# A triangular inverse on 64x64 blocks, rewritten on 32x32 diagonal blocks with one corner product

**Profile.** One profiled execution on the slowest core, in us unless ns is written; L12 is line 12 of the kernel. 1 busy time (PEld: TensorE's weight loads), 2 busy tenths in 40 slices (PEclk: granted clock), 3 DMA queues, 4 the chain that ended last, 5 costly groups with the idle time before them and its releaser, 6 DMA issues.

```text
span 2639.0 us, 58393 instructions
## 1 busy us (share of the span) xinstructions
PE 2560.3 (97%) x23356; PEld 2402.8 (91%) x23356; DVE 1588.5 (60%) x2802; ACT 1122.9 (43%) x1514; POOL 62.8 (2%) x59
## 2 busy tenths in 40 slices
PE   5999999999999999998999999999999999999997
PEld 4988888888888888887899999999999999999996
DVE  5667777776776677775444556655444444445665
ACT  3544555555444445554333333444324324323333
POOL 0000000000000000000000000000000000000000
PEclk8999999999999999999999999999999999999999
DMA  5543334334343434343466765565655655655653
GB/s 158 154 113 93 105 94 108 98 96 109 96 112 96 112 91 108 91 110 82 135 184 185 219 189 159 161 169 163 173 161 159 174 160 160 174 159 161 168 145 97
DMA packets 699658, 361.60 MB, mean 137 GB/s; under 512 B 43905, under 2 KB 698531, under 8 KB 698659
## 3 DMA queue, kind: packets, MB, share of 16 engines
q1 hardware_dynamic: 699598, 360.76, 50.3%
HBM read 346.13 MB, written 14.59 MB: 137 GB/s over the span
## 4 chain that ended last, share of the span: by engine, by line
PE 90%; DVE 5%; DMA 2%; ACT 1%; issue 1%; SPq 0%; DVEq 0%; ACTq 0%
PE bank L615 89%; DVE sd L1678 1%; PE bank L644 1%; DVE yc L1352 1%; DMA raw<-w_in 1%; DVE wl L1690 1%; DVE nrm L1352 0%; DVE bv L1352 0%; DMA gb_scratch<-gat 0%; DVE wl L1346 0%; ACT ysq L1169 0%; DVE sd L1355 0%; DMA ga_scratch<-gat 0%; DMA nsq<-ga_scratch 0%; ACT sd L1172 0%
## 5 line engine op out<-in xcount | busy, mean ns | idle before, releaser
L615 PE MATMUL bank<-xh,wh 128*128 128x288 f32 (+1 forms) x3136 | 1001.5, 319 | 15.9 <-DVE xl L1349 8.8
L615 PE MATMUL bank<-xh,wl 128*128 128x288 f32 (+1 forms) x3136 | 931.0, 297 | 1.4 <-issue 1.4
L615 PE MATMUL bank<-xl,wh 128*128 128x288 f32 (+1 forms) x3136 | 931.4, 297 | 0.0
L615 PEld LDWEIGHTS bank<-xh,wh 128*128 128x128 f32 x3136 | 592.7, 189 | 55.2 <-issue 13.6
L1346 DVE TENSOR_TENSOR wl<-raw,wh 128x2048 fp32r<-128x2048 f32 x206 | 472.0, 2291 | 233.8 <-ACT wh L1040 233.8
L615 PEld LDWEIGHTS bank<-xl,wh 128*128 128x128 f32 x3136 | 594.2, 189 | 6.0
L615 PEld LDWEIGHTS bank<-xh,wl 128*128 128x128 f32 x3136 | 593.5, 189 | 1.6 <-issue 1.6
L615 PE MATMUL bank<-sbh,wl 128*128 128x288 f32 x1792 | 532.1, 297 | 0.0
L615 PE MATMUL bank<-sbh,wh 128*128 128x288 f32 x1792 | 529.4, 295 | 1.6 <-DVE wl L1346 1.6
L615 PE MATMUL bank<-sbl,wh 128*128 128x288 f32 x1792 | 529.9, 296 | 0.0
L1040 ACT ACTIVATE wh<-raw 128x2048 fp32r<-128x2048 f32 x206 | 392.7, 1906 | 285.4 <-PE bank L615 276.2
(11 more groups left out here) (276 smaller groups left out, 2457.6 us busy)
## 6 DMA issues: line engine op xcount, KB each, us to landing
raw<-w_in SPq DMA_DIRECT2D x116, 1024.0 KB, 5.6
raw<-w_up SPq DMA_DIRECT2D x64, 1024.0 KB, 6.3
raw<-w_down SPq DMA_DIRECT2D x64, 1024.0 KB, 5.9
raw<-w_rg_o SPq DMA_DIRECT2D x16, 1024.0 KB, 6.0
raw<-w_rw_o SPq DMA_DIRECT2D x16, 1024.0 KB, 6.0
raw<-w_o SPq DMA_DIRECT2D x16, 1024.0 KB, 5.9
raw<-w_ple_gate SPq DMA_DIRECT2D x16, 1024.0 KB, 6.0
s<-state_rwkv SPq DMA_DIRECT2D x32, 128.0 KB, 4.0
```

Source lines behind the costliest of these rows:

```text
L615: return pe.matmul(out, lhsT, rhs, start=start, stop=stop, skip_group_check=True)
```

**Starting point.**

- time, median of 3 runs: 2641.2 us (2640.57 to 2642.54)
- the profiled execution's time: 2640.9 us
- its span: 2639.0 us
- TensorE matmul busy: 2560.3 us, 97%
- TensorE weight load busy: 2402.8 us, 91%
- VectorE busy: 1588.5 us, 60%
- ScalarE busy: 1122.9 us, 43%
- DMA: 137 GB/s over the span

**Task.**

```python
def step(S, inp):
    r_t, k_t, v_t, w_t, kk_t, b_t = inp
    sa = jnp.einsum('bhij,bhj->bhi', S, -kk_t)
    S = (S * w_t[:, :, None, :] + sa[..., None] * b_t[:, :, None, :]
         + v_t[..., None] * k_t[:, :, None, :])
    y = jnp.einsum('bhij,bhj->bhi', S, r_t)
    return S, y
```

**Modification.** The doublings up to size 32 (the first in `pairwise`, then levels 1 to 4) act inside 32x32 diagonal blocks only. These blocks are stored compactly: 128 rows are four row tiles of 32, and each of the four q takes 32 columns. A matmul of a level then reads 32 rows and writes 32 rows, and there are twice as many of them. The last level makes the corner between two 32x32 blocks by one product with the upper off-diagonal part of `ab`, and a multiplication with the identity moves the second block's inverse into the right columns. `pairwise` makes the diagonal 32x32 blocks and the corner by matmuls of their own. The diff, cut to its core:

```diff
@@ -60,7 +60,11 @@
 
 
 (C_ID, C_BD, C_ONE, C_AM, C_LM, C_SAM, C_SEYE, C_SYE, C_SEQ, C_SQT, C_ID2, C_END) = np.cumsum(
-    [0, 128, 128, 128, 4 * 64, 6 * 64, 128, 64, 32, 256, 8, 64]).tolist()
+    [0, 128, 128, 128, 4 * 64, 8 * 32, 128, 64, 32, 256, 8, 64]).tolist()
+
+
+BLK = 32
+C_FIRST, C_EYE, C_UP = C_LM + 5 * BLK, C_LM + 6 * BLK, C_LM + 7 * BLK
 
 
 def constants():
@@ -77,8 +81,12 @@
 
     i, j = i % CHUNK, np.arange(CHUNK)[None, :]
     c[:, C_AM:C_AM + 4 * CHUNK] = np.concatenate([half(j, i, 1), i <= j, i < j, i <= j], 1)
-    for l in range(6):
-        c[:, C_LM + l * CHUNK:C_LM + (l + 1) * CHUNK] = half(i, j, 2 ** l)
+    bi, bj = i % BLK, np.arange(BLK)[None, :]
+    for l in range(5):
+        c[:, C_LM + l * BLK:C_LM + (l + 1) * BLK] = half(bi, bj, 2 ** l)
+    c[:, C_FIRST:C_FIRST + BLK] = half(bj, bi, 1)
+    c[:, C_EYE:C_EYE + BLK] = bi == bj
+    c[:, C_UP] = (i < BLK)[:, 0]
     row, t = np.arange(P)[:, None], np.arange(SAMP)[None, :]
     s, first = row % SAMP, row // SAMP % 2 == 0
     own = s % NB == t % NB
@@ -223,10 +231,10 @@
 
             both = mb("both", [P, 9 * 4 * CHUNK])
             ams = both[:, 0:16 * CHUNK].rearrange("p (q t) -> p q t", q=4)
-            am = both[:, 16 * CHUNK:].rearrange("p (l q t) -> p l q t", l=5, q=4)
-            ab, yy = mb("ab", [P, 4, CHUNK]), mb("yy", [P, 4, CHUNK])
-            inv = mb("inv", [P, 8 * CHUNK])
-            tt, tn = (inv[:, k * 256:(k + 1) * 256].rearrange("p (q t) -> p q t", q=4) for k in range(2))
+            am = both[:, 16 * CHUNK:16 * CHUNK + 16 * BLK].rearrange("p (l q t) -> p l q t", l=4, q=4)
+            ab, yy = mb("ab", [P, 4, CHUNK]), mb("yy", [P, 4, BLK])
+            inv, tt = mb("inv", [P, 8 * BLK]), mb("tt", [P, 4, CHUNK])
+            tb, tn = (inv[:, k * 4 * BLK:(k + 1) * 4 * BLK].rearrange("p (q t) -> p q t", q=4) for k in range(2))
             sam, sq2, syy = mb("sam", [P, 4, SAMP]), mb("sq2", [P, 2, 2 * SAMP]), mb("syy", [P, SAMP])
             s0, ms = mb("s0", [P, NB, P]), mb("ms", [P, NB, P])
             aex, bke = mb("aex", [P, NB, 2, SAMP]), mb("bke", [P, NB, HEAD])
@@ -743,44 +751,64 @@
                     pe.wait_ge(bonus_read, count)
                     pe.wait_ge(gout_read, count)
                     pe.wait_ge(rgi_sig, count)
-                    for part, src in enumerate((btl, ktl)):
-                        for g in range(2):
-                            for c in (2 * g, 2 * g + 1):
-                                cols, rc = slice(SAMP + c * CHUNK, SAMP + (c + 1) * CHUNK), slice((c % 2) * CHUNK, (c % 2 + 1) * CHUNK)
-                                for h in range(2):
-                                    rows_h, o = slice(h * HEAD, (h + 1) * HEAD), g * 256 + part * 128
-                                    done = mm(bank[4 + h][rc, o:o + 128], src[rows_h, cols], ar[rows_h, :, cols], True, True)
-                                    if part and c == NCH - 1:
-                                        done.then_inc(pair_mm, 1)
-                    count = apart(one)
                     pe.wait_ge(turn_read, count)
                     for c in range(NCH):
-                        cols, rc = slice(SAMP + c * CHUNK, SAMP + (c + 1) * CHUNK), slice((c % 2) * CHUNK, (c % 2 + 1) * CHUNK)
-                        for h in range(2):
-                            rows_h, o = slice(h * HEAD, (h + 1) * HEAD), c // 2 * CHUNK
-                            done = mm(bank[2 + h][rc, o:o + CHUNK], ar[rows_h, 0, cols], btl[rows_h, cols], True, True)
+                        for b in range(2):
+                            o, rows_b = SAMP + c * CHUNK, slice((c % 2) * CHUNK + b * BLK, (c % 2) * CHUNK + (b + 1) * BLK)
+                            cols, upto = slice(o + b * BLK, o + (b + 1) * BLK), slice(o, o + (b + 1) * BLK)
+                            g32, g64 = c // 2 * BLK, c // 2 * CHUNK
+                            for h in range(2):
+                                rows_h = head_rows(h)
+                                mm(bank[4 + h][rows_b, g32:g32 + BLK], btl[rows_h, cols], ar[rows_h, 0, cols], True, True)
+                            for h in range(2):
+                                rows_h = head_rows(h)
+                                done = mm(bank[2 + h][rows_b, g64 + (1 - b) * BLK:g64 + CHUNK], ar[rows_h, 0, cols], btl[rows_h, upto], True, True)
                     done.then_inc(pair_mm, 1)
+                    for part, src in enumerate((btl, ktl)):
+                        for c in range(NCH):
+                            cols, rc = slice(SAMP + c * CHUNK, SAMP + (c + 1) * CHUNK), slice((c % 2) * CHUNK, (c % 2 + 1) * CHUNK)
+                            for h in range(2):
+                                rows_h, o = slice(h * HEAD, (h + 1) * HEAD), c // 2 * 256 + part * 128
+                                if part == 0:
+                                    mm(bank[4 + h][rc, o + 64:o + 128], src[rows_h, cols], ar[rows_h, 1, cols], True, True)
+                                else:
+                                    done = mm(bank[4 + h][rc, o:o + 128], src[rows_h, cols], ar[rows_h, :, cols], True, True)
+                                    if c == NCH - 1:
+                                        done.then_inc(pair_mm, 1)
                 elif name[:6] == "invert":
 
                     l, part, count = int(name[6]), name[7], apart(one)
-                    halves = [(q, bank[6], slice(c * CHUNK, (c + 1) * CHUNK)) for q in range(4) for c in range(2)]
+                    blocks = [slice(k * BLK, (k + 1) * BLK) for k in range(4)]
+
+                    def to(rows, first, q):
+                        return bank[6][rows, first + q * BLK:first + (q + 1) * BLK]
+
                     if part == "a":
                         pe.wait_ge(tn_ready[l - 1], count)
                         if l == 2:
                             pe.wait_ge(am_ready, count)
-                        for q, out, rc in halves:
-                            done = mm(out[rc, q * CHUNK:(q + 1) * CHUNK], am[rc, l - 1, q, :], tt[rc, q, :], True, True)
+                        for q in range(4):
+                            if l < 5:
+                                for rb in blocks:
+                                    done = mm(to(rb, 256, q), am[rb, l - 1, q, :], tb[rb, q, :], True, True)
+                            else:
+                                for k in (0, 2):
+                                    done = mm(to(blocks[k], 256, q), ab[blocks[k + 1], q, 0:BLK], tb[blocks[k + 1], q, :], True, True)
                         done.then_inc(yy_mm, 1)
                     else:
                         pe.wait_ge(yy_read[l - 1], count)
                         if l == 1:
                             pe.wait_ge(pair_read, count)
-                        for q, out, rc in halves:
-                            done = mm(out[rc, q * CHUNK:(q + 1) * CHUNK], tn[rc, q, :], yy[rc, q, :], True, True)
+                        for q in range(4):
+                            for k, rb in enumerate(blocks):
+                                if l < 5 or k % 2 == 0:
+                                    done = mm(to(rb, 0, q), tn[rb, q, :], yy[rb, q, :], True, True)
+                                else:
+                                    done = mm(to(rb, 0, q), cst[rb, C_EYE:C_EYE + BLK], tb[rb, q, :], True, True)
                         if l < 5:
-                            for q, out, rc in halves:
-                                o = 256 + q * CHUNK
-                                done = mm(out[rc, o:o + CHUNK], yy[rc, q, :], tn[rc, q, :], True, True)
+                            for q in range(4):
+                                for rb in blocks:
+                                    done = mm(to(rb, 128, q), yy[rb, q, :], tn[rb, q, :], True, True)
                         done.then_inc(tn_mm, 1)
                 elif name == "state_in":
                     pe.wait_ge(s0_in, 32 * one)
@@ -1131,12 +1159,12 @@
                         ins = act.activation(skv[head_rows(h), :, :], turned[head_rows(h), :, h, :], ACT.Copy)
                     ins.then_inc(turn_read, 1)
                 elif name == "pairwise":
-                    act.wait_ge(pair_mm, 3 * one)
+                    act.wait_ge(pair_mm, 3 * p + 1)
                     for h in range(2):
                         act.activation(ab[:, 2 * h:2 * h + 2, :].rearrange("p a b -> p (a b)"), bank[2 + h][:, 0:2 * CHUNK], ACT.Copy).then_inc(ab_read, 1)
                 elif name[:6] == "invert" and name[7] == "a":
                     act.wait_ge(yy_mm, 5 * p + int(name[6]))
-                    act.activation(yy[:].rearrange("p a b -> p (a b)"), bank[6][:, 0:256], ACT.Copy).then_inc(yy_read[int(name[6]) - 1], 1)
+                    act.activation(yy[:].rearrange("p a b -> p (a b)"), bank[6][:, 256:256 + 4 * BLK], ACT.Copy).then_inc(yy_read[int(name[6]) - 1], 1)
                 elif name == "state_in":
                     act.wait_ge(state_mm, one)
                     for b in range(2):
```

(30 more changed lines are left out.)

**Estimate beforehand.** TensorE was taken to bound the kernel, with 90% of the chain. About 2.2 us a step saved in the inverse, less 0.6 us for the pairwise stage, nets 1.6 us, 26 us in sixteen steps: 2615 us, range 2592 to 2641.

**Outcome.** Change in run time: -1.2%.

The changed kernel takes 2609.7 us (median of 4 runs, 2608.5 to 2612.6), the kernel before 2640.9 us beside it: 31.2 us less, ratio 0.9882 with a 95% interval of 0.9865 to 0.9899. The profiled execution spans 2608.6 us.

The account below looks back on a forecast made before the run.

Parts of the forecast that it names:

- TensorE bounds the steps: Where the change acts, TensorE carries 90% of the chain that ended last, so its time saved comes off the end.
- The spacing of passes: In the inverse after the change, f32 passes on four tiles follow 11 ns apart, between 7 and 14.
- the forecast's own sum: Inverse per step: 224 passes, 7.2 us before; 432 passes, 4.75 us plus 0.2 after; about 2.2 us saved.
- The pairwise stage: From 24 to 48 matmuls, new 32-wide ones four in a row on two tiles: 0.6 us added to about 1.26.
- A saving that was counted and could not come: All inverse matmuls of a step, 112 before and 216 after, counted in the TensorE saving of about 2.2 us.
- VectorE off the path: Smaller VectorE evictions and masks (512 to 256, 1024 to 384 elements) shorten nothing TensorE waits for; VectorE has 5% of chain.
- The rival: Passes have an issue floor near 15 to 16 ns on any tile: about 2649 us; slower by over 0.2% 0.12.

**Why the prediction was right, and where its terms were off.**

The forecast was 2615 us, between 2592 and 2641, faster with a chance of 0.76. Measured were 2609.7 us, 31.2 us less against the 26 us forecast.

**Main cause.** The inverse's time on TensorE goes by the columns that stream through one tile, and the change spreads the same work over four tiles instead of two. One product of a level took 0.51 us before and takes 0.28 us after (start to start), and this makes up the 2.7 us that the inverse saves in a step of 72.5 us. It is shown from both sides. With the old 64x64 products kept in number, shape and evictions, but their outputs spread over all four quadrants in levels 2 to 5, one product took 0.28 us too and the kernel 2612.1 us. (That the two times are so near is partly chance: that kernel lost 5.5 us to a new wait and kept the old level 1, and it was spared the longer pairwise stage and the stops told below.) With the new matmuls issued so that four in a row fall on one tile, the kernel took 2686.9 us. A second PSUM bank without the quadrants left it at 2642.8 us. On two and on four tiles a product's time follows passes times columns per pass divided by tiles side by side:

| kernel | passes x columns / tiles | one product, us |
|---|---|---|
| before | 16 x 64 / 2 = 512 | 0.51 |
| before, on four quadrants | 16 x 64 / 4 = 256 | 0.28 |
| changed | 32 x 32 / 4 = 256 | 0.28 |
| changed, columns doubled | 32 x 64 / 4 = 512 | 0.48 |
| changed, one tile after the other | 32 x 32 / 1 = 1024 | 0.61 |

The last row is off the rule, since there the next product begins on a free tile before the last one is done. So the order costs less than a factor of four.

The Trainium skill, TensorEngine Tiling (Array Packing), Key Properties, says that different tiles can run loads and matmuls in parallel; the trace agrees, with 8.8 ns between passes that follow 23 ns apart when four matmuls in a row share a tile, 2.6 times as fast and not four times.

**TensorE bounds the steps.** Right: 90% of the chain that ended last before and after, and the time saved in a step (72.5 to about 70.4 us) agrees with the sum of what its insertions lost, 2.0 us.

**The spacing of passes.** Forecast were 11 ns, between 7 and 14; measured are 8.8. The lower figure comes from the halved columns: with the columns doubled again on the same tiles it was 15 ns and the kernel took 2640.7 us. The forecast took 14 ns for four 64-wide tiles from the pairwise stage, where the old products on four quadrants measured 17.5; half of that is the 8.8. Its estimate of 11 ns did not carry the halving through. The inverse saved 2.7 us a step outside the slot named below, and not 2.2. At 8.8 ns the forecast's own sum gives 3.2 us; it is less because one product of fourteen could save nothing (below) and because the last product of a second half lost 0.16 us instead of 0.23.

**The pairwise stage.** Forecast +0.6 us a step, measured +0.37 (1.35 to 1.73 us). The mechanism was right (its new products fall four in a row on two tiles, and there are twice as many matmuls), the price was too high: the new small products take 0.81 us where the ones that they replace took 0.34, but the others fell from 0.92 to 0.83 us.

**The cost that the prediction did not have.** The slot (one of the 48 pieces of a step) in which the first product of level 4 stands between two small products for the samples grew from 1.02 to 1.38 us in the loop, 0.36 us a step, although its inverse product is shorter. This is the loop body's instructions: 168 instruction packets were moved instead of 43, and TensorE stopped, in each of the loop's steps after the 30th of the product's 32 passes and for up to 0.6 us. With 117 inverse matmuls a step left out elsewhere the packets fell to 44 and the slot to 1.02 us.

**A saving that was counted and could not come.** The forecast counted every product of the inverse as TensorE time saved. The one in that slot saves nothing even without the stops, where it saves 0.23 us in the others. The second small product there waits for ScalarE's copy of the first one's result: it starts 0.69 us after the first and 0.14 us after the copy's end in the kernel before, with the old products on four quadrants and with the thinned loop alike, though the inverse's last pass starts 0.11, 0.35 and 0.20 us before it. The slot's 1.02 us is this chain's. Moving the small product to another slot was not tried.

**VectorE off the path.** This step of the forecast failed in part: it said that the smaller evictions and masks shorten nothing that TensorE waits for. Nothing measured speaks against that in the kernel before, but a TensorE that is 2 us a step faster catches up with VectorE. With four quadrants and the old long evictions it waited for VectorE's weight split in one slot, which grew by 0.39 us, 5.5 us in 14 steps; in the changed kernel this slot stayed at 0.45 us, with about 0.12 us to spare. With longer evictions in the changed kernel the time rose from 2609.7 to 2617.9 us; 2.8 us of that is this wait, and 3.9 us are longer stops in the slot told above, whose link to the evictions stays open. So the smaller evictions are worth some us of the 31, in part not by what they save themselves but because they keep a new wait away.

**The rival.** A floor of 15 to 16 ns per pass, whatever the tile, would have given 2649 us. There is none: 8.8 ns.

Taken per step the misses are 0.5 us too little for the inverse, 0.2 us too much for the pairwise stage, and 0.36 us not seen. They partly cancel, so that the total came within 5 us is partly luck.

**What to carry to other kernels.**

For small f32 matmuls, count columns per tile: passes times columns, divided by how many tiles take turns. More and smaller products pay only if neighbours in program order fall on different tiles; the same matmuls in another order were 77 us apart here. Before cutting blocks smaller, look whether the old ones can take turns on all quadrants, since that came within 3 us with half the inverse's matmuls, here with an output layout that was not made usable. Before counting a faster product as time saved, look whether what follows it waits for another engine anyway. When the engine that bounds gets faster, look slot by slot how early the others are, since work that was hidden becomes a wait. Unrolled loop bodies have a size too: watch the packets of the instruction queue and when they are moved.

**What the hardware showed that was not expected.**

- The longer loop body is loaded anew in each iteration (168 instruction packets of 16.4 KB instead of 43, about nine in each iteration instead of none), and this shows only where instructions are used up fastest: no stop with passes of about 23 or 15 ns; at 8.8 ns the 31st pass starts 0.07 to 0.62 us after the 30th, 1.25 to 1.6 us after a packet has landed.
- The profile calls this stop "issue"; one run of passes then appears as two rows, x30 and x2.
- The spacing of f32 passes by tiles: four 32x32 tiles 8.8 ns with 32 columns and 15 ns with 64, two 64x64 tiles 32 ns, four 64x64 tiles 17.5 ns.
- A TensorE product that waits for a ScalarE copy of 128x32 started 0.14 us after the copy's end in the loop and 0.05 us after it in straight code (the run with four quadrants).
